# One filler burst per band-attention item, two float32r passes for the head norm sums, and one pair of matmuls for the latent norm sums

**Profiler page.** One profiled execution on the slowest core, in us unless ns is written; L12 is line 12 of the kernel. 1 busy time (PEld: TensorE's weight loads), 2 busy tenths in 40 slices (PEclk: granted clock), 3 DMA queues, 4 the chain that ended last, 5 costly groups with the idle time before them and its releaser, 6 DMA issues.

```text
span 2656.0 us, 32832 instructions
## 1 busy us (share of the span) xinstructions
PE 2568.2 (97%) x12744; PEld 2120.7 (80%) x12744; DVE 1475.7 (56%) x1809; ACT 898.1 (34%) x1256; POOL 1076.8 (41%) x770
## 2 busy tenths in 40 slices
PE   7999999899999989999999999999999999999997
PEld 6888887677788768888888887788888777888876
DVE  4485632366655687676752254668874423555554
ACT  5244234322222343333330022355642322444432
POOL 3453523211233478888853343333355322111111
PEclk9999999999999999999999999999999999999999
DMA  3101021101252122222252221211132211000022
GB/s 131 48 25 40 32 80 40 52 33 45 96 186 75 40 77 83 83 84 81 86 182 98 68 64 64 107 48 39 41 126 79 107 62 30 20 20 17 25 81 78
DMA packets 52887, 184.01 MB, mean 69 GB/s; under 512 B 5408, under 2 KB 9760, under 8 KB 51360
## 3 DMA queue, kind: packets, MB, share of 16 engines
q1 hardware_dynamic: 46560, 147.08, 16.5%
q10 hardware_dynamic: 6208, 35.27, 3.4%
HBM read 149.83 MB, written 32.51 MB: 69 GB/s over the span
## 4 chain that ended last, share of the span: by engine, by line
PE 84%; DVE 9%; ACT 4%; issue 3%; POOL 1%; DMA 0%; ACTq 0%; DVEq 0%; SPq 0%; POOLq 0%
PE ps L780 12%; PE ps L782 12%; PE ps L781 12%; PE ps L844 5%; PE ps L846 5%; PE ps L845 5%; PE ps L1081 5%; PE ps L1083 5%; PE ps L1082 5%; PE ps L1263 2%; PE ps L910 1%; PE ps L1005 1%; PE ps L1025 1%; PE ps L1253 1%; PE ps L1013 1%
## 5 line engine op out<-in xcount | busy, mean ns | idle before, releaser
L580 POOL TENSOR_TENSOR derived_vectors<-w_staged 1x1 f32<-1x1 f32 x162 | 40.7, 251 | 1410.0 <-PE ps L782 694.5
L583 POOL TENSOR_TENSOR w_low<-w_staged,w_high 128x1024 fp32r<-128x1024 f32 x162 | 434.7, 2683 | 13.0
L844 PE MATMUL ps<-h_mix_high,w_high 128*128 128x512 f32 x688 | 282.7, 411 | 4.6 <-DVE z_hgrn_f L1892 4.6
L846 PE MATMUL ps<-h_mix_high,w_low 128*128 128x512 f32 x688 | 270.3, 393 | 0.0
L845 PE MATMUL ps<-h_mix_low,w_high 128*128 128x512 f32 x688 | 269.5, 392 | 0.0
L581 POOL CAST w_high<-w_staged 128x1024 fp32r<-128x1024 f32 x162 | 167.7, 1035 | 0.0
L844 PEld LDWEIGHTS ps<-h_mix_high,w_high 128*128 128x128 f32 x688 | 130.3, 189 | 30.5 <-issue 6.4
L846 PEld LDWEIGHTS ps<-h_mix_high,w_low 128*128 128x128 f32 x688 | 129.8, 189 | 28.4
L845 PEld LDWEIGHTS ps<-h_mix_low,w_high 128*128 128x128 f32 x688 | 130.4, 190 | 25.2 <-issue 1.0
L780 PE MATMUL ps<-act_high,w_high 128*128 128x512 f32 x352 | 137.0, 389 | 0.7 <-DVE act_low L1829 0.7
L782 PE MATMUL ps<-act_high,w_low 128*128 128x512 f32 x352 | 136.9, 389 | 0.0
(11 more groups left out here) (504 smaller groups left out, 6903.4 us busy)
## 6 DMA issues: line engine op xcount, KB each, us to landing
w_staged<-weights_in SPq DMA_DIRECT2D x178, 512.0 KB, 3.5
w_staged_late<-weights_in SPq DMA_DIRECT2D x22, 512.0 KB, 4.0
gates_loaded<-gates ACTq DMA_DIRECT2D x8, 1024.0 KB, 7.5
gates<-tmp SPq DMA_DIRECT2D x16, 512.0 KB, 2.6
act_raw<-gates SPq DMA_DIRECT2D x16, 512.0 KB, 7.5
gates<-gates_staged_late SPq DMA_DIRECT2D x22, 256.0 KB, 2.0
x_in<-xT_in SPq DMA_DIRECT2D x8, 512.0 KB, 8.1
x_mid<-xT_in ACTq DMA_DIRECT2D x1, 4096.0 KB, 13.4
```

What stands on the lines that cost most here:

```text
L583: nc.gpsimd.tensor_tensor(w_low[:, j], w_staged[:, j], f32(w_high[:, j]), ALU.subtract).then_inc(s_split, 1)
L844: nc.tensor.matmul(ps[:, bank], wH, h1H[:, c, tok], start=(c == 0), stop=False)
L846: done = nc.tensor.matmul(ps[:, bank], wL, h1H[:, c, tok], start=False, stop=(c == DC - 1))
```

**Starting point.**

| what | value |
|---|---|
| time, median of 3 runs | 2657.68 us (2657.38 to 2662.53) |
| profiled execution: its own time, its span | 2657.86 us, 2656.0 us |
| mean granted TensorE clock | 0.992 |
| TensorE matmul (PE) busy | 2568.2 us, 97% |
| TensorE weight load (PEld) busy | 2120.7 us, 80% |
| VectorE (DVE) / ScalarE (ACT) / GpSimd (POOL) busy | 1475.7 / 898.1 / 1076.8 us |
| 390 to 512 us (head norms): PE busy, DVE busy, ACT busy | 115.39, 33.19, 51.08 us of 122 |
| 512 to 712 us (band attention): PE busy, DVE busy, ACT busy | 193.09, 124.26, 54.55 us of 200 |

**Task.**

```python
def head_rms(t, g):                       # over the last axis, here 64 wide
    return t * lax.rsqrt(jnp.mean(t * t, axis=-1, keepdims=True) + EPS) * g

def band_attention(q, k, v, qn_g, kn_g, rel_bias):      # 8 heads of 64
    qh = head_rms(q.reshape(bsz, seq, B_HEADS, B_HD), qn_g)
    kh = head_rms(k.reshape(bsz, seq, B_HEADS, B_HD), kn_g)
    ...
    scores = jnp.einsum('bnqhd,bnkhd->bnhqk', qc, kb) * (B_HD ** -0.5)
    scores = jnp.where(valid[None, :, None, None, :], scores + bias[None, None], -1e30)
    probs = jax.nn.softmax(scores, axis=-1)
    o = jnp.einsum('bnhqk,bnkhd->bnqhd', probs, vb)

# first block
z = rmsnorm(x, norm_mix_g[li]) @ w_in[li]               # 1024 x 6656
qa, fa, ia, ga, qb, kb, vb, gate_a, gate_b = jnp.split(z, split_at, axis=-1)
oa = hgrn2_mixer(...)
ob = band_attention(qb, kb, vb, ...)
merged = sigmoid(gate_a) * (oa @ w_branch_a[li]) + sigmoid(gate_b) * (ob @ w_branch_b[li])
...
# second block
ckr = rms_norm(x_stream, norm_kv) @ w_dkv
c_kv = rms_norm(ckr[..., :KV_RANK], kv_norm)            # KV_RANK = 256
u = rms_norm(x, norm_g) @ w_in
c_q = rms_norm(u[..., :Q_RANK], q_norm)                 # Q_RANK = 384
gate = u[..., Q_RANK:]
```

**Patch.** The head squares are split into a float32r high part (ScalarE) and low part (VectorE), and each pair of sums is two passes in float32r. In band attention the values of item p-1 come behind the scores of item p+1, the two half fillers of an item become one burst between the two heads' transposes (split around the transposes of the inverse sums in each fourth item), and the inverses of a block are taken and copied earlier. For the latent norms VectorE adds the squares of the chunks, and one pair of fp32 matmuls sums them.

```diff
--- before.py
+++ after.py
@@ -249,6 +249,8 @@
         band_stat = at("band_sums", [P, 2, 2, HEADS_B], MISC + 23296)
         head_ones = at("head_ones", [P, P], MISC + 22528)
         ident_r = at("identity_r", [P, P], MISC + 23424, F32R)
+        head_ones_r = at("head_ones_r", [P, P], MISC + 22528, F32R)
+        squares_high, squares_low = at("head_squares_high", [P, S], MISC + 4096, F32R), at("head_squares_low", [P, S], MISC + 16384, F32R)
         probs_b = at("probs_band", [P, 2, 2, 640], MISC + 4096)
         probsT_b = at("probs_band_T", [P, 2, 640], MISC + 14336)
         ob = full("o_band", 4, F32, 0, 4)
@@ -317,6 +319,7 @@
         causal = at("causal_mask", [P, P], R(1, 28) + 512)
         causal_r = at("causal_mask_r", [P, P], R(1, 30), F32R)
         cos_sin = at("cos_sin", [P, 2, S], R(4, 24))
+        latent_squares = at("latent_squares", [P, S], R(4, 28))
         cgate = full("mla_gate", 0)
         k_nopeH, k_nopeL = full("k_nope_high", 2, F32R, 0, 2), full("k_nope_low", 2, F32R, 8, 2)
         q_nopeH, q_nopeL = full("q_nope_high", 2, F32R, 16, 2), full("q_nope_low", 2, F32R, 24, 2)
@@ -398,6 +401,7 @@
         result_sum = Continued(s_hw, 8)
         act_stored, pair_loaded = Continued(s_hm, 16), [s_load, s_gin]
         block_raw, block_high, block_low, corner_term = Continued(s_hst, 14), Continued(s_h2, 16), Continued(s_hout, 8), Continued(s_iTe, 8)
+        squares_lowered, latent_added = Continued(s_ha, 12), Continued(s_hscan, 2)
         s_out, s_fin = sem("out_stored"), sem("out_ready")
         s_fsq, s_fsum = sem("last_squares"), sem("last_square_sum")
 
@@ -956,12 +960,13 @@
             def band_sums(c):
 
                 if c == 0:
-                    pe.wait_ge(s_bconst, 16)
+                    pe.wait_ge(s_ldone, 3)
                     pe.wait_ge(s_hout, 8)
-                pe.wait_ge(s_bsq, c + 1)
+                pe.wait_ge(*squares_lowered.at(c + 1))
                 await_at_least(pe, s_brstd, 2 * c)
                 for h in range(2):
-                    nc.tensor.matmul(ps[:, 4 + h], head_ones[:], tmp[:, half_of(h)], start=True, stop=True).then_inc(s_bsum, 1)
+                    nc.tensor.matmul(ps[:, 4 + h], head_ones_r[:], squares_high[:, half_of(h)], start=True, stop=False)
+                    nc.tensor.matmul(ps[:, 4 + h], head_ones_r[:], squares_low[:, half_of(h)], start=False, stop=True).then_inc(s_bsum, 1)
 
             def values_by_token(t):
                 await_at_least(pe, s_vt, t - 1)
@@ -1013,8 +1018,10 @@
                     last = nc.tensor.transpose(transposed_flat[:, k * P:(k + 1) * P], probs_b[:, p % 2, e, k * P:(k + 1) * P], ident[:])
                 last.then_inc(band.transposed, 1)
 
-            def band_filler(p, e):
-                projected("gates2", p // 4, p // 2 % 2, 4 * (p % 2) + 2 * e, 4 * (p % 2) + 2 * e + 2)
+            def band_filler(p, part=None):
+
+                first, last = {None: (0, 4), 0: (0, 2), 1: (2, 4)}[part]
+                projected("gates2", p // 4, p // 2 % 2, 4 * (p % 2) + first, 4 * (p % 2) + last)
 
             def band_values(p):
                 c, j, nk = band.items[p]
@@ -1028,23 +1035,32 @@
 
             def band_inverses(p):
 
-                c, j, _ = band.items[p]
-                if c == 3:
-                    pe.wait_ge(s_sums, p // 4 + 1)
-                    for k in range(4):
-                        last = nc.tensor.transpose(transposed_flat[:, k * P:(k + 1) * P], inverse_wide[:, k], ident[:])
-                    last.then_inc(s_invT, 1)
+                pe.wait_ge(s_sums, p // 4 + 1)
+                pe.wait_ge(band.copied, 2 * p + 1)
+                for k in range(4):
+                    last = nc.tensor.transpose(transposed_flat[:, k * P:(k + 1) * P], inverse_wide[:, k], ident[:])
+                last.then_inc(s_invT, 1)
 
             band_scores(0)
             for p in range(len(band.items)):
                 if p + 1 < len(band.items):
                     band_scores(p + 1)
-                await_at_least(pe, s_inverse, p // 4)
-                for e in range(2):
-                    band_transposes(p, e)
-                    band_filler(p, e)
-                band_values(p)
-                band_inverses(p)
+                if p:
+                    band_values(p - 1)
+                else:
+                    band_filler(p)
+                band_transposes(p, 0)
+                if p == 0:
+                    pass
+                elif p % 4 == 3:
+                    band_filler(p, 0)
+                    band_inverses(p)
+                    band_filler(p, 1)
+                    pe.wait_ge(s_inverse, p // 4 + 1)
+                else:
+                    band_filler(p)
+                band_transposes(p, 1)
+            band_values(len(band.items) - 1)
             for t in (8, 9):
                 unit_of("gates2", t)
 
@@ -1157,12 +1173,10 @@
             def latent(k):
 
                 def hook():
-                    chunks = 2 + k
-                    for c in range(chunks):
-                        pe.wait_ge(s_c2, 2 * k + c + 1)
-                        await_at_least(pe, s_crstd, 2 * k)
-                        for h in range(2):
-                            nc.tensor.matmul(ps[:, 4 + h], ones[:], acc[:, half_of(h)], start=(c == 0), stop=(c == chunks - 1)).then_inc(s_cs, 1)
+                    pe.wait_ge(*latent_added.at(1 + 2 * k))
+                    await_at_least(pe, s_crstd, 2 * k)
+                    for h in range(2):
+                        nc.tensor.matmul(ps[:, 4 + h], ones[:], acc[:, half_of(h)], start=True, stop=True).then_inc(s_cs, 1)
                 return hook
 
             gemm("cq", (h6H, h6L), lambda r: (s_l, 44 + r + 1), latent(0))
@@ -1344,6 +1358,8 @@
             nc.scalar.activation(derived[:, 21:31], V(V_LAM, RB), ACT.Abs).then_inc(s_ldone, 1)
             act.wait_ge(s_ldone, 1)
             nc.scalar.activation(derived[:, 31:41], derived[:, 21:31], ACT.Exp, scale=-1.0).then_inc(s_ldone, 1)
+            act.wait_ge(s_bconst, 16)
+            nc.scalar.activation(head_ones_r[:], head_ones[:], ACT.Copy)
             nc.scalar.activation(ident_r[:], ident[:], ACT.Copy).then_inc(s_ldone, 1)
 
 
@@ -1440,6 +1456,8 @@
                 unit_read("zqk", c, 1)
                 await_at_least(act, s_bsum, 2 * c)
                 nc.scalar.activation(tmp[:], qk_b[:, c], ACT.Square).then_inc(s_bsq, 1)
+                act.wait_ge(s_bsq, 2 * c + 1)
+                nc.scalar.activation(squares_high[:], tmp[:], ACT.Copy).then_inc(s_bsq, 1)
 
             def head_rstd(c):
                 act.wait_ge(s_bsum, 2 * c + 2)
@@ -1462,6 +1480,11 @@
 
             for h in range(2):
                 act.wait_ge(s_gst[h], 16 * GATE_FIRST["gates1"])
+            def inverse_copied(blocks_done):
+                act.wait_ge(s_invT, blocks_done)
+                await_at_least(act, band.outL, blocks_done - 1)
+                nc.scalar.activation(inverse_sums[:].rearrange("p c t -> p (c t)"), ps[:, 4], ACT.Copy).then_inc(s_inverse, 1)
+
             for p, (c, j, nk) in enumerate(band.items):
                 for e in range(2):
                     q = (2 * p + e) % 4
@@ -1469,15 +1492,11 @@
                     await_at_least(act, band.transposed, 2 * p + e - 3)
                     nc.scalar.activation(probs_b[:, p % 2, e, 0:nk * P], band_scores_of(p, e), ACT.Exp, bias=stat[:, 4 + q:5 + q],
                                          accum_out=band_sum(p, e)).then_inc(band.probed, 1)
-                if p >= 4 and c == 0:
-                    act.wait_ge(s_invT, p // 4)
-                    await_at_least(act, band.outL, p // 4 - 1)
-                    nc.scalar.activation(inverse_sums[:].rearrange("p c t -> p (c t)"), ps[:, 4], ACT.Copy).then_inc(s_inverse, 1)
+                    if p >= 4 and c == 0 and e == 0:
+                        inverse_copied(p // 4)
+            inverse_copied(NT)
             for m in range(4):
                 nc.scalar.activation(oaH[:, m], oa[m // GH][:, m % GH], ACT.Copy).then_inc(s_oh, 1)
-            act.wait_ge(s_invT, NT)
-            act.wait_ge(band.outL, NT - 1)
-            nc.scalar.activation(inverse_sums[:].rearrange("p c t -> p (c t)"), ps[:, 4], ACT.Copy).then_inc(s_inverse, 1)
 
 
             def gates_in(m, j):
@@ -1485,6 +1504,7 @@
                     act.wait_ge(s_gst[h], 16 * (2 * m + 2))
                 act.dma_start(gate_in[:, j], a["gates"].rearrange("(g m) p n -> m p g n", g=2)[bass.ds(m, 1)].rearrange("m p g n -> p (m g) n")).then_inc(s_gin[j], 16)
 
+            act.wait_ge(band.summed, len(band.items))
             for j in range(2):
                 gates_in(j, j)
             act.wait_ge(band.outL, NT)
@@ -1723,19 +1743,20 @@
 
             act.dma_start(a["x_spill_mla"], x4[:]).then_inc(s_xs5, 16)
 
-            n = 0
             for k, (stage, chunks, width, src, H) in enumerate((("dkv", 2, 256, ckv, ckvH), ("cq", 3, 384, cq, cqH))):
```

(25 more changed lines are left out.)

**Predicted.** TensorE, busy 97% of the span, was taken to bound the kernel. Head sums 6.4, latent sums 9 and band attention 12 us sum to 27.4 us, giving 2630.5 us, range 2623 to 2642.

**Effect.** Run time stayed within half a per cent, down by 0.46%.

| | before | after |
|---|---|---|
| median | 2660.09 us (7 runs) | 2646.8 us (7 runs) |
| profiled execution: time, span | 2657.86 us, 2656.0 us | 2644.31 us, 2642.2 us |
| first band scores less first head sums | 107.30 us | 108.14 us |
| first merge matmul less first band scores | 228.33 us | 223.00 us |
| first matmul on `cq_high` less first on `h_mla_high` (latent norms) | 134.83 us | 125.43 us |

The ratio is 0.9954, with a 95% interval of 0.9944 to 0.9963: 12.2 us faster, where 27 us was forecast (the two medians are 13.3 us apart). By stages of the two profiled executions the span changes by +0.8 us (head norms), -5.3 us (band attention), -9.4 us (latent norms), and 0.1 us elsewhere, together -13.8 us.

What follows compares the result with a forecast made beforehand.

Steps and rivals of the forecast that it cites:

- Head sums: Head norms: float32r passes of 0.23 us replace fp32 pairs of 1.72 us; eight pairs give back 6.4 us.
- the longer chain from one sum to the next: Head norms: the added copy and VectorE's low part lengthen it by about 2.3 us, just covered by an 11 us projection unit.
- Latent sums: Latent norms: three links go, each 1.15 us of waiting and about 1.85 us of matmuls, 9 us in all.
- Band attention: Band stage: 13 us of waits and some 3 us of switching go, 4 us taken off for overruns, net 12 us.
- The waits: Band: some 7 us of weight-load idling ahead of second transposes, about as long for the values; 13 us go.
- 3 us for switching: Band: some 3 us of switching go with one burst of twelve matmuls and the values one item late.
- scores would now wait at times for the second exponential: Band: exponential ends 4.7 us behind the scores, covering work about 5.1 us; gate or block-finishing items overrun, 4 us off.
- The danger named as the strongest one: Band: VectorE's chain loops all 32 items, each 1.2 us longer; 38 us return, about 2668 us; slower by over 0.2%: 0.02.

**Why the forecast of 2630.5 us missed by 16 us.**

**The main cause: one piece of VectorE work changed its place.** The change gained 12.2 us (0.9954, interval 0.9944 to 0.9963). Its largest loss against the forecast is the preparation of the band bias, 16 small VectorE instructions that took 5.0 us before and 6.0 us after. They used to run while VectorE was idle; the new subtraction for the low part of the squares was put ahead of them, and it waits 8.15 us for ScalarE. So the preparation began at 434.63 us instead of 427.24, the next projection was read and the second chunk before it scaled only by 443.1, ScalarE's logarithm, which needs that, began at 443.2, and the fifth of the eight pairs of head sums began at 453.21 us, behind a wait of 4.87 us. TensorE then got half its clock (1.2 instead of 2.4 GHz; granted 0.56 from 453 to 459 us) for 12 matmuls, so that the next sums came 14.27 us later instead of 11.78: 2.5 us more. With the preparation alone put back ahead of the subtraction, the head stage (from the first head sums to the first band scores) took 100.63 us instead of 108.14, 7.5 us less, with neither the wait nor the slow stretch. This is nearly half of the miss.

**Head sums, forecast 6.4 us for float32r passes in place of fp32 sums.** The size was right for the matmuls: a pair of sums takes 0.91 us instead of 1.72, and with the bias preparation put back the stage is 6.7 us shorter than before (107.30 to 100.63). The step that failed is that the longer chain from one sum to the next would be just covered by a projection unit of 11 us. It counted what the change adds (a copy and a subtraction, about 2.3 us), and not what stands behind it in VectorE's program and must now wait with it. As it stands, the head part made the stage 0.8 us longer (108.14 instead of 107.30 us), and with the head sums alone put back as before the ratio was 0.9947 (0.9930 to 0.9963), no worse than the 0.9954 with them.

**Latent sums, forecast 9 us for the pairs of sums behind the first of each norm.** Measured 9.4 us in the stage (134.83 to 125.43). The step was right in mechanism and size: three such pairs, each 1.15 us of waiting and about 1.9 us of matmuls, went, and no wait stands at the sums that are left, so VectorE's additions passed under a projection. This part was read from the two traces alone; no run undid it by itself.

**Band attention, forecast 12 us, measured 5.3 us.** Three things were missed:
- The waits were over-counted. The forecast read some 7 us of lost time ahead of the transposes out of idle times of the weight loads (14.3 us in 29 places over all 32 items), supposed as much again ahead of the values, and added 3 us for switching. TensorE's own waits for the copies before were 4.4 us in 14 places, all in items with 5 key tiles, and 2.0 us in 4 places ahead of values. Such a wait is recorded as 0.31 us but costs 0.48 us from start to start: six filler matmuls took 1.94 us to the next transposes with it and 1.46 us without. From scores to scores, ordinary items with 5 tiles fell by that, from 7.13 to 6.63 us, and items with 3 tiles or fewer stayed the same (four took 21.4 us before and 21.5 us after), as no wait for a copy was there to be removed. All items from the third to the last give 8.4 us.
- The order of the first item was not read. Its filler stands ahead of its transposes, so the first copy, VectorE's next maximum and its exponential all come late; TensorE waits 1.01 and 1.59 us. With the bias preparation put back as well as that filler moved behind the first transposes, as in all other items, the band took 220.06 us; with the bias preparation alone put back it took 223.00.
- The end gives back 1.4 us (31.27 us from the last scores to the next stage instead of 29.82): it holds one more item's values, and two waits of 0.38 us for copies that nothing covers any more.

**The burst was given credit that belongs to the late values.** The forecast gave the joined filler its share, with 3 us for switching. With the bias preparation put back, the fillers split again and the values still late, the ordinary items took the same 6.63 us and the band 222.27 instead of 223.00 us. Switching between fillers and transposes once more costs nothing that shows. Late values alone remove the waits: by the traces VectorE takes the next maximum while TensorE does values, ahead of the transposes. One burst with the values in their old place was not run, so what a burst would give alone is open.

**What was right.** The forecast that scores would now wait at times for the second exponential held: 0.6 us three times, at every fourth of the 5-tile items, 1.9 us in all, where 4 us had been taken off. The danger named as the strongest one, VectorE's chain as the loop of all items, did not come about. With both orders mended (the bias preparation ahead of the subtraction, the first item's filler behind its first transposes) the kernel took 2633.66 us beside 2662.62 for the kernel before, 29 us less by the medians and 28 us by the ratio (0.9895, interval 0.9879 to 0.9912). The two profiled executions, both at a mean granted clock of 0.992, are 24.5 us apart (2656.0 and 2631.5 us), and the stages add up to that (6.7, 8.3 and 9.4 us); so that the medians come near the 27 us forecast does not bear the forecast out. By the lengths of the stages the change as made and the kernel before differ by 13.8 us where 27.4 were forecast; of these 13.6 us, two orders of instructions explain 10.4 (7.5 us in the head stage and 2.9 us in the first item), and the over-counted waits with the end of the band explain 3.7 (12 less the 8.3 us that the band gave with the first item mended). That is 0.5 us too much, as the head sums without their stall and the latent sums gave 0.3 and 0.4 us more than forecast.

**What to carry to other kernels.**

When an instruction that waits is put into an in-order engine's program, look first at what stands behind it there: work that filled an idle time moves behind the wait, and an engine at 57% of its time can then stop the one at 97%. Size waits by the distance between the same two instructions on the bounding engine, item by item and shape by shape, and not by idle times of its weight loads. When a change reorders a loop, read its first and last round by themselves, and run each half of the reordering alone before crediting either.

**What the runs showed of the hardware.**

The clock of TensorE falls in some executions at a place where it doesn't in others, with the same instructions and a wait of the same length just before. At the place below it fell in two of the six profiled kernels. TensorE of the kernel with the bias preparation put back, at 187 us, in a stage that nothing here touches, has a row with its granted clock from 189 to 194 us, and the changed kernel has the same two below it:

```profile
186.83 2.80 PE L914 MATMUL ps<-hgrn_decayed_qk 128*128 128x64 f32 x16 [0.34 <-DVE hgrn_decayed_qk L1989]
189.00:194.00 5.00, 5.00 (x14) 0.50 0.00 0
```

```profile
187.03 2.00 PE L914 MATMUL ps<-hgrn_decayed_qk 128*128 128x64 f32 x16 [0.34 <-DVE hgrn_decayed_qk L1989]
189.00:194.00 5.00, 5.00 (x24) 1.00 0.00 0
```

Both waited 0.34 us just before; one then ran 14 matmuls in 5 us at half clock, the other 24 at the full one. The two kernels with this stretch started their head sums at 400.41 and 400.26 us, the four without it at 397.11 to 398.79. This is the size of the effects looked for, so they are read here from the length of a stage and not from spans. At the start of band attention, where TensorE waited 2.53 us and, one set of scores later, 4.08 us, the granted clock was 0.50 to 0.52 in all six (over 5 to 10 us from there).

At half clock the 512-column matmuls started 0.43 us apart and at full clock 0.23 us apart. The Trainium skill, page "TensorE: Matmul & The Clock Gate", section "Wait — 56ns, not 53.3ns?", gives 426.7 ns and 215.7 ns for back-to-back matmuls of that size. The trace agrees with the first; its 0.227 us at full clock, with a weight load to each matmul, is 5% above the second, and the measurement decides here.
